# A conditioned decoder layer on eight cores: RMSNorm moved from whole stages to single tiles, transposed in bf16

## The chip, the cores and the metric

The kernel runs on the eight cores of one Trainium2 chip. The metric is the device time in microseconds of the slowest core. No data goes between the cores: each one takes half of one sequence (4096 positions, 32 tiles of 128) of a batch of four, and one tile ahead of it.

## The reference

One decoder layer with model width 1024 and feed-forward width 2816. Each of its three sub-layers, and the end, starts from an RMSNorm; the three in the layer are followed by a shift and a scale that come from a conditioning vector.

```
h = modulate(rms_norm(x, g1), sh1, sc1);  x = x + 0.5 * gt1 * swiglu(h, w1_gu, w1_down)
h = modulate(rms_norm(x, g2), sh2, sc2);  proj = h @ w_in          # b, c, u, q, k, v, z_conv, z_attn
    y_conv = (b * short_conv(c * u)) @ w_conv_proj
    y_attn = sliding_window_attention(rope(q), rope(k), v, sinks) @ w_attn_proj   # window 128, 16 heads, 4 kv heads
    x = x + gt2 * ((sigmoid(z_conv) * y_conv + sigmoid(z_attn) * y_attn) @ w_out)
h = modulate(rms_norm(x, g3), sh3, sc3);  x = x + 0.5 * gt3 * swiglu(h, w2_gu, w2_down)
return rms_norm(x, g_final)

rms_norm(x, g) = x * rsqrt(mean(x * x) + 1e-6) * g        modulate(h, sh, sc) = h * (1 + sc) + sh
```

## The kernel before, in words

A core works through its 32 tiles in five groups of 7, 7, 6, 6 and 6. In group 0 the first FFN and the mixer's key side also do the tile ahead (slot 0), so that they have 8 tiles there; everything else has the group's own. For each group the order is `ffn` (first), `mixer`, `ffn` (second), `final`. The residual of the group stays in SBUF in fp32 (`xres`, one tile of 128 positions by 1024 a slot). What the projections read is `hT`, bf16, the normalised input transposed, with the model dimension on the partitions.

**Order of the work.** There is no planner. `E(engine, fn, reads, writes)` adds an operation to one list, `Tracker` derives from the keys which earlier operations it depends on, and `finalize` turns the list into one stream for each engine in the order of the list, with a semaphore wait ahead of an operation where one is needed. An engine executes its stream in order. So the place at which the Python code emits an operation decides what stands in front of it and behind it on its engine.

**Norm.** `norm_to_hT` (L340) does all tiles of the group at the head of a sub-layer. `rstd_for` (L324) takes a Square with a row sum for every tile on ScalarE (L329), then once for all tiles a scale on VectorE (L332), a square root on ScalarE (L335) and a reciprocal on VectorE (L337). Then for each tile: VectorE scales the tile in fp32 into one of two buffers `xn` (L345), TensorE transposes it in eight pieces of 128x128 in fp32 into two PSUM banks (L351), and the eight pieces are evicted with the gain and the shift applied, in turn by ScalarE (L360) and VectorE (L365). All eight write the key `("hT", t)`, so that each waits for the one before it.

**FFN.** Two halves of 11 slabs. A slab is a DMA of 512 KB of fp32 weights into one of three bf16 `ring` buffers (L245, on GpSimd's queue), 16 matmuls a chunk of up to 512 positions (L396), a Silu on ScalarE (L401) and a product on VectorE (L403). After 11 slabs the half's down-projection runs tile by tile: 22 matmuls into two PSUM banks (L413), then VectorE multiplies each bank by the gate (L419) and adds it to the residual (L422). The down weights `wdhb` (L386) are loaded on GpSimd's queue at the third slab, in three parts, and wait until the previous user of the buffer is done.

**Mixer.** Eight slabs of 768 KB for the convolution branch (L478), gated projections, queries, keys and values, attention, a second gated projection, and an output projection tile by tile: 16 matmuls (L559), then the same two steps on VectorE (L565, L568).

**Final.** `final` (L733) does `rstd_for` over the group, then for each tile one operation on VectorE into `xn` (L741) and a store on SyncE's queue (L744). `load_x` (L747) then issues the loads of the next group's tiles into `xres` on the same queue (L753), and the next group's `ffn` begins with its norm. GpSimd's stream before holds DMA issues only: the first three slabs of the next sub-layer are issued as soon as their ring buffers are free.

Of the kernel before, what the change touches and what calls it, by code (L numbers as in the profile page):

```python
# [7 lines left out]
F32 = mybir.dt.float32  # L8
# [5 lines left out]
D = 1024  # L14
# [125 lines left out]
class Builder:  # L140
# [37 lines left out]
    def alloc(self, es):  # L178
# [14 lines left out]
        self.xn = sb("xn", [128, 2, D], F32)  # L193
# [105 lines left out]
    def ada_finish(self, n):  # L299
# [9 lines left out]
        for k in range(8):  # L309
            E("dve", lambda e, k=k: e.tensor_scalar(out=self.xn[:, 0, k * 128:(k + 1) * 128], in0=self.idf[:],  # L310
                                                    scalar1=self.modcol[:, c0 + 16 + k:c0 + 17 + k], scalar2=gsc,
                                                    op0=ALU.mult, op1=ALU.mult),
              reads=mrd + ["idf"], writes=[("xn", 0)])
        for half in range(2):
# [3 lines left out]
                rhs=self.xn[:, 0, half * 512:(half + 1) * 512], start=True, stop=True),  # L318
              reads=["ones", ("xn", 0)], writes=[("ps", b)])
# [4 lines left out]
    def rstd_for(self, slots):  # L324
        E = self.E
        a, b = slots[0], slots[-1] + 1
        for t in slots:
            E("dve", lambda e, t=t: e.memset(self.stat[:, 0, t:t + 1], 0.0), writes=[("ss", t)])  # L328
            E("act", lambda e, t=t: e.activation(out=self.ybf[:], in_=self.xres[:, t, :], func=AF.Square,  # L329
                                                 accum_out=self.stat[:, 0, t:t + 1]),  # L330
              reads=[("x", t), ("ss", t)], writes=[("ss", t), ("ybf", 0), ("ybf", 1)])
        E("dve", lambda e: e.tensor_scalar(out=self.stat[:, 1, a:b], in0=self.stat[:, 0, a:b],  # L332
                                           scalar1=1.0 / D, scalar2=EPS, op0=ALU.mult, op1=ALU.add),
          reads=[("ss", t) for t in slots], writes=[("rstd", t) for t in slots])
        E("act", lambda e: e.activation(out=self.stat[:, 1, a:b], in_=self.stat[:, 1, a:b], func=AF.Sqrt),  # L335
          reads=[("rstd", t) for t in slots], writes=[("rstd", t) for t in slots])
        E("dve", lambda e: e.reciprocal(out=self.stat[:, 1, a:b], in_=self.stat[:, 1, a:b]),  # L337
          reads=[("rstd", t) for t in slots], writes=[("rstd", t) for t in slots])

    def norm_to_hT(self, slots, n):  # L340
        E = self.E
        self.rstd_for(slots)
        for t in slots:
            xi = self.rr("xn", [0, 1])
            E("dve", lambda e, t=t, xi=xi: e.tensor_scalar(out=self.xn[:, xi, :], in0=self.xres[:, t, :],  # L345
                                                           scalar1=self.stat[:, 1, t:t + 1], scalar2=None, op0=ALU.mult),
              reads=[("x", t), ("rstd", t)], writes=[("xn", xi)])
            b0 = self.rr("psT", [4, 6])
            for k in range(8):
                bb = b0 + k // 4  # L350
                E("pe", lambda e, k=k, bb=bb, xi=xi: e.transpose(  # L351
                    out=self.ps[:, bb * 512 + (k % 4) * 128: bb * 512 + (k % 4 + 1) * 128],
                    in_=self.xn[:, xi, k * 128:(k + 1) * 128], identity=self.idf[:]),
                  reads=[("xn", xi), "idf"], writes=[("ps", bb)])
            for k in range(8):
                bb = b0 + k // 4
                src = self.ps[:, bb * 512 + (k % 4) * 128: bb * 512 + (k % 4 + 1) * 128]
                dst = self.hT[:, k, t * 128:(t + 1) * 128]
                if k % 2 == 0:
                    E("act", lambda e, src=src, dst=dst, k=k: e.activation(  # L360
                        out=dst, in_=src, func=AF.Identity, scale=self.gs[:, 2 * n, k:k + 1],
                        bias=self.gs[:, 2 * n + 1, k:k + 1]),
                      reads=[("ps", bb), ("gs", 2 * n), ("gs", 2 * n + 1)], writes=[("hT", t)])
                else:
                    E("dve", lambda e, src=src, dst=dst, k=k: e.tensor_scalar(  # L365
                        out=dst, in0=src, scalar1=self.gs[:, 2 * n, k:k + 1], scalar2=self.gs[:, 2 * n + 1, k:k + 1],
                        op0=ALU.mult, op1=ALU.add),
                      reads=[("ps", bb), ("gs", 2 * n), ("gs", 2 * n + 1)], writes=[("hT", t)])

    def ffn(self, g, fi, lo, extra=None):  # L370
# [4 lines left out]
        self.norm_to_hT(slots, n)  # L375
        chunks = self.nchunks(lo, ns)
        actT = self.R
        for hh in range(2):
# [30 lines left out]
            for t in slots:  # L409
# [7 lines left out]
                for oh, b in ((0, b0), (1, b1)):  # L417
# [7 lines left out]
                      reads=[tk, ("x", t)], writes=[("x", t)])  # L425

# [11 lines left out]
    def mixer(self, g):  # L438
# [8 lines left out]
        self.norm_to_hT(list(range(lo, ns)), 1)  # L447
# [107 lines left out]
        for t in range(1, ns):  # L555
# [7 lines left out]
            for oh, b in ((0, b0), (1, b1)):  # L563
# [6 lines left out]
                    in1=tp, op=ALU.add), reads=[tk, ("x", t)], writes=[("x", t)])  # L570

# [161 lines left out]
    def final(self, g):  # L733
        E = self.E
        cfg = self.cfg
        ns = cfg.groups[g] + 1
        tile0 = sum(cfg.groups[:g])
        self.rstd_for(list(range(1, ns)))
# [230 lines left out]
```

How the kernel before makes its waits and increments, by code:

```python
            def replay(eng, name):  # L803
                mysem = sems[("E", name)]
                for item in streams[name]:
                    if item[0] == "wait":
                        eng.wait_ge(sems[item[1]], item[2])
                    else:
                        op = item[1]
                        ins = op.fn(eng)
                        if op.dma_sem is not None:
                            ins.then_inc(sems[("D", op.dma_sem)], 16)
                        elif op.needed:
                            ins.then_inc(mysem, 1)
```

## Time and profile before

| | us |
|---|---|
| runs shown: median of two | 5317.52 |
| the two runs | 5130.44 and 5504.59 |
| profiled execution, its own time | 5102.75 |
| span of its slowest core (core 2) | 5101.2 |
| spans of all eight cores | 5056.2 to 5101.2 |
| TensorE matmul busy / weight loads | 3687.2 (72%) / 2077.4 (41%) |
| VectorE / ScalarE / GpSimd busy | 1963.4 (38%) / 1211.4 (24%) / 261.1 (5%) |

The device time of a run is its slowest core's. The profiled execution is one run, and everything that is read from the trace belongs to that run. Matmuls are pipelined, so a busy TensorE is not one at its peak. The number under PEclk in a row of stretches is the share of full speed (2.4 GHz) at which TensorE was clocked in it: 0.50 is 1.2 GHz. The DMA share is that of the core's 16 DMA engines. Every time in a row is in microseconds from the span's start, and L with a number is a line of the kernel before.

### The profile page before, as it was taken

Reading aid. Unit: us, or ns where it says so; the run is one execution under the profiler, and the core shown is the slowest. Engines: PE = TensorE matmul, PEld = TensorE weight load, DVE = VectorE, ACT = ScalarE, POOL = GpSimd, SP = SyncE. Lnnn points to the kernel's source line nnn. Section 1 sums busy time; section 2 is a strip of 40 time slices with the busy share of each in tenths; the row PEclk is TensorE's granted clock in tenths of the full one; section 3 lists DMA queues with packets and bytes.
Section 4 is the critical chain, followed back from the end, with each engine's and each line's share of the span. In section 5 each row is a group of like instructions: output and inputs, shape, how many; then the busy total and the mean of one; then the engine's idle time right before and its main releaser. Section 6 shows DMA issues by size and latency. Waiting matters only on the chain.

```text
span 5101.2 us, 61814 instructions; the slowest of 8 cores (5056.2 to 5101.2 us)
## 1 busy us (share of the span) xinstructions
PE 3687.2 (72%) x21469; PEld 2077.4 (41%) x21776; DVE 1963.4 (38%) x3639; ACT 1211.4 (24%) x2650; POOL 261.1 (5%) x498
## 2 busy tenths in 40 slices
PE   1776984696796947795968479496956858686677
PEld 1333443343443533443435345253533434444444
DVE  1123555422234454232344542324454233345533
ACT  1102116211202063212021621211153121213321
POOL 0000000000000000000000000000000000000000
PEclk8887995798797958897989589698967979897788
DMA  5652340345342402244425035352413444343233
GB/s 112 116 93 48 61 71 1 56 75 112 62 75 52 82 15 53 49 73 116 84 55 91 1 68 96 93 98 55 82 26 56 81 113 81 57 80 51 34 69 81
DMA packets 83535, 353.72 MB, mean 69 GB/s; under 512 B 10016, under 2 KB 10144, under 8 KB 77472
## 3 DMA queue, kind: packets, MB, share of 16 engines
q0 software_dynamic: 71136, 309.89, 35.3%
q1 hardware_dynamic: 12096, 39.86, 2.1%
q8 instruction: 182, 2.98, 0.2%
q14 instruction: 121, 0.99, 0.1%
HBM read 642.79 MB, written 16.78 MB: 129 GB/s over the span
## 4 chain that ended last, share of the span: by engine, by line
PE 60%; DVE 13%; ACT 12%; issue 7%; DMA 7%; DVEq 0%; ACTq 0%; SPq 0%; POOL 0%; POOLq 0%
PE ps L396 22%; PE ps L413 12%; PE ps L478 5%; ACT P L663 5%; PE ps L584 4%; PE ps L515 4%; DMA ring<-wgu 4%; PE ps L588 4%; ACT hT L360 3%; DVE ast L654 3%; PE ps L351 2%; DVE hT L365 2%; PE ps L531 2%; PE ps L559 2%; ACT ybf L329 2%
## 5 line engine op out<-in xcount | busy, mean ns | idle before, releaser
L396 PE MATMUL ps<-hT,ring 128*128 128x512 bf16 (+2 forms) x6918 | 1281.5, 347 | 71.2 <-DMA ring<-wgu 63.1
L396 PEld LDWEIGHTS ps<-hT,ring 128*128 128x128 bf16 x7040 | 700.4, 100 | 650.3 <-issue 133.1
L351 PE MATMUL ps<-idf,xn 128*128 128x128 f32 x784 | 190.1, 424 | 711.4 <-DVE xn L345 711.4
L403 DVE TENSOR_TENSOR R<-tmp,ps 128x512 bf16<-128x512 f32 (+2 forms) x440 | 258.6, 588 | 1058.5 <-PE ps L396 1045.1
L413 PE MATMUL ps<-wdhb,R 128*128 128x512 bf16 x2798 | 616.1, 379 | 3.3
L401 ACT ACTIVATE tmp<-ps 128x512 f32<-128x512 f32 (+2 forms) x440 | 227.6, 517 | 1418.6 <-PE ps L396 1387.6
L351 PEld LDWEIGHTS ps<-idf,xn 128*128 128x128 f32 x784 | 153.7, 223 | 750.3 <-issue 750.3
L413 PEld LDWEIGHTS ps<-wdhb,R 128*128 128x128 bf16 x2860 | 279.9, 98 | 333.9
L478 PE MATMUL ps<-hT,ring 128*128 128x512 bf16 (+2 forms) x1880 | 354.3, 346 | 60.1 <-DVE R L500 54.3
L365 DVE TENSOR_SCALAR hT<-ps,gs 128x128 bf16<-128x128 f32 x392 | 160.7, 410 | 400.1 <-ACT hT L360 393.0
L675 PE MATMUL ps<-idb,P 128*128 128x128 bf16 x1024 | 125.9, 300 | 241.4 <-ACT P L663 241.4
L663 ACT ACTIVATE P<-Sm,ast 128x256 bf16<-128x256 f32 x512 | 259.6, 507 | 125.4 <-DVE ast L657 39.8
L419 DVE TENSOR_TENSOR tmp<-ps,bc 128x512 f32<-128x512 f32 x260 | 178.9, 688 | 284.9 <-PE ps L413 284.9
L360 ACT ACTIVATE hT<-ps,gs 128x128 bf16<-128x128 f32 x392 | 179.3, 457 | 445.9 <-PE ps L351 253.5
L478 PEld LDWEIGHTS ps<-hT,ring 128*128 128x128 bf16 x1920 | 188.1, 99 | 226.7 <-issue 80.0
L329 ACT ACTIVATE ybf<-xres 128x1024 bf16<-128x1024 f32 x130 | 137.3, 1056 | 572.6 <-DVE stat L328 464.6
L584 PE MATMUL ps<-R,ring 128*128 128x512 bf16 (+2 forms) x1240 | 246.4, 342 | 28.3 <-DVE R L500 8.3
L588 PE MATMUL ps<-hT,ring 128*128 128x512 bf16 (+2 forms) x1280 | 250.4, 339 | 0.0
L515 PE MATMUL ps<-hT,ring 128*128 128x512 bf16 (+2 forms) x1260 | 221.4, 336 | 1.1
L654 DVE TENSOR_REDUCE ast<-Sm 128x4 f32<-128x1024 f32 x128 | 156.2, 1220 | 144.9 <-ACT P L663 138.8
L675 PEld LDWEIGHTS ps<-idb,P 128*128 128x128 bf16 x1024 | 95.8, 136 | 268.8 <-issue 268.8
L245 POOL DMA_DIRECT2D ring<-wgu x220 | 116.2, 528 | 1707.5 <-PE ps L396 1480.6
(89 smaller groups left out, 3022.1 us busy)
## 6 DMA issues: line engine op xcount, KB each, us to landing
ring<-wgu POOLq DMA_DIRECT2D x220, 512.0 KB, 5.3
wdhb<-wdh POOLq DMA_DIRECT2D x40, 1024.0 KB, 12.1
ring<-wcv POOLq DMA_DIRECT2D x40, 768.0 KB, 7.0
ring<-wcp POOLq DMA_DIRECT2D x40, 512.0 KB, 5.1
ring<-wq POOLq DMA_DIRECT2D x40, 512.0 KB, 5.1
ring<-wap POOLq DMA_DIRECT2D x40, 512.0 KB, 5.1
ring<-wada POOLq DMA_DIRECT2D x24, 768.0 KB, 10.7
xres<-xin SPq DMA_DIRECT2D x33, 512.0 KB, 7.5
```

The lines of the kernel that those rows point to most:

```text
L351: E("pe", lambda e, k=k, bb=bb, xi=xi: e.transpose(out=self.ps[:, bb * 512 + (k % 4) * 128: bb * 512 + (k % 4 + 1) * 128], in_=self.xn[:, ...
L360: E("act", lambda e, src=src, dst=dst, k=k: e.activation(out=dst, in_=src, func=AF.Identity, scale=self.gs[:, 2 * n, k:k + 1], bias=self.g ...
L365: E("dve", lambda e, src=src, dst=dst, k=k: e.tensor_scalar(out=dst, in0=src, scalar1=self.gs[:, 2 * n, k:k + 1], scalar2=self.gs[:, 2 * n ...
L396: E("pe", lambda e, half=half, b=b, k=k, sv=sv, c0=c0, c1=c1, nn=nn: e.matmul(out=self.bank(b, nn), lhsT=sv[:, k, half * 128:(half + 1) * ...
L403: E("dve", lambda e, tp=tp, bb=bb, nn=nn, jj=jj, c0=c0, c1=c1: e.tensor_tensor(out=actT[:, jj, c0:c1], in0=tp[:, 0:nn], in1=self.bank(bb, ...
L413: E("pe", lambda e, jj=jj, oh=oh, b=b, t=t: e.matmul(out=self.bank(b), lhsT=actT[:, jj, t * 128:(t + 1) * 128], rhs=self.wdh[:, jj, oh * 5 ...
L478: E("pe", lambda e, m=m, b=b, k=k, sv=sv, c0=c0, c1=c1, nn=nn: e.matmul(out=self.bank(b, nn), lhsT=sv[:, k, m * 128:(m + 1) * 128], rhs=se ...
L515: E("pe", lambda e, m=m, b=b, k=k, sv=sv, c0=c0, c1=c1, nn=nn: e.matmul(out=self.bank(b, nn), lhsT=sv[:, k, m * 128:(m + 1) * 128], rhs=se ...
L584: E("pe", lambda e, k=k, by=by, sv=sv, c0=c0, c1=c1, nn=nn: e.matmul(out=self.bank(by, nn), lhsT=sv[:, k, 0:128], rhs=Y[:, k, c0:c1], star ...
L588: E("pe", lambda e, k=k, bz=bz, sv=sv, c0=c0, c1=c1, nn=nn: e.matmul(out=self.bank(bz, nn), lhsT=sv[:, k, 128:256], rhs=self.hT[:, k, c0:c ...
L654: E("dve", lambda e, si=si, kg=kg, negm=negm: e.tensor_reduce(out=negm[:, 4 * kg:4 * kg + 4], in_=self.Sm[:, si, :, :], axis=AX.X, op=ALU. ...
L663: E("act", lambda e, si=si, hh=hh, h=h, negm=negm, rsum=rsum: e.activation(out=self.P[:, si, hh, :], in_=self.Sm[:, si, hh, :], func=AF.Ex ...
```

## The change

`norm_to_hT` and its stage are gone. `norm_tile(t, n)` does one tile, and it is emitted inside the sub-layer before: after the eviction of tile t in the second down-projection of the first FFN (for the mixer), in the mixer's output projection (for the second FFN), and in the second down-projection of the second FFN (for the next group's first FFN). In the last place it comes behind `final_tile(g, t)`, which normalises and stores tile t, and `load_x_tile(g + 1, t)`, which loads the next group's tile into the slot. The first group's norm stays ahead of everything, tile by tile. Group 1 has one tile more than group 2, so that its last tile is only finished and stored.

Within a tile, the scaled tile is written in bf16, the eight transposes are bf16 and fill one PSUM bank, VectorE multiplies all of it by the gain in one operation into a new fp32 buffer `nt`, and GpSimd adds the shift in one operation and writes `hT`. The output of `final_tile` also goes through `nt`. The Square's main output goes to a buffer of its own, `junk`, in place of `ybf`. `ntmp` goes from 6 to 5 buffers. The setup's gate broadcast uses `nt` in place of `xn`.

```diff
-        self.xn = sb("xn", [128, 2, D], F32)
+        self.xn = sb("xn", [128, 2, D], BF16)
+        self.nt = sb("nt", [128, 2, D], F32)
+        self.junk = sb("junk", [128, D], BF16)
...
-    def rstd_for(self, slots):
...
-    def norm_to_hT(self, slots, n):
...
+    def rstd_tile(self, t):
+        E = self.E
+        E("dve", lambda e: e.memset(self.stat[:, 0, t:t + 1], 0.0), writes=[("ss", t)])
+        E("act", lambda e: e.activation(out=self.junk[:], in_=self.xres[:, t, :], func=AF.Square,
+                                        accum_out=self.stat[:, 0, t:t + 1]),
+          reads=[("x", t), ("ss", t)], writes=[("ss", t)])
...
+    def norm_tile(self, t, n, banks=(0, 1, 2, 3)):
+        E = self.E
+        self.rstd_tile(t)
+        xi = self.rr("xn", [0, 1])
+        E("dve", lambda e: e.tensor_scalar(out=self.xn[:, xi, :], in0=self.xres[:, t, :],
+                                           scalar1=self.stat[:, 1, t:t + 1], scalar2=None, op0=ALU.mult),
+          reads=[("x", t), ("rstd", t)], writes=[("xn", xi)])
+        bb = self.rr("psT", list(banks))
+        pv = self.bank_bf(bb)
+        for k in range(8):
+            E("pe", lambda e, k=k: e.transpose(out=pv[:, k * 128:(k + 1) * 128], in_=self.xn[:, xi, k * 128:(k + 1) * 128],
+                                               identity=self.idb[:]),
+              reads=[("xn", xi), "idb"], writes=[("ps", bb)])
+        ni = self.rr("nt", [0, 1])
+        ntv = self.nt[:, ni, :].rearrange("p (k c) -> p k c", k=8)
+        E("dve", lambda e: e.tensor_tensor(out=ntv, in0=pv.rearrange("p (k c) -> p k c", k=8),
+                                           in1=self.gs[:, 2 * n, :].unsqueeze(2).to_broadcast([128, 8, 128]), op=ALU.mult),
+          reads=[("ps", bb), ("gs", 2 * n)], writes=[("nt", ni)])
+        E("pool", lambda e: e.tensor_tensor(out=self.hT[:, :, t * 128:(t + 1) * 128], in0=ntv,
+                                            in1=self.gs[:, 2 * n + 1, :].unsqueeze(2).to_broadcast([128, 8, 128]), op=ALU.add),
+          reads=[("nt", ni), ("gs", 2 * n + 1)], writes=[("hT", t)])
...
-        self.norm_to_hT(slots, n)
...
+                if hh == 1 and after_tile is not None:
+                    after_tile(t)
...
-        self.norm_to_hT(list(range(lo, ns)), 1)
...
+            if after_tile is not None:
+                after_tile(t)
...
-    def final(self, g):
...
-    def load_x(self, g):
...
+    def final_tile(self, g, t):
+        E = self.E
+        tile0 = sum(self.cfg.groups[:g])
+        self.rstd_tile(t)
+        oi = self.rr("nt", [0, 1])
+        E("dve", lambda e: e.scalar_tensor_tensor(
+            out=self.nt[:, oi, :], in0=self.xres[:, t, :], scalar=self.stat[:, 1, t:t + 1], in1=self.bc[:, 3, :],
+            op0=ALU.mult, op1=ALU.mult), reads=[("x", t), ("rstd", t), ("bc", 3)], writes=[("nt", oi)])
+        E("sp", lambda e: e.dma_start(out=self.d_out[tile0 + t - 1], in_=self.nt[:, oi, :]),
+          reads=[("nt", oi)], writes=[("out", tile0 + t - 1)], dma_sem="st%d" % oi)
...
+            for t in range(0, cfg.groups[0] + 1):
+                self.norm_tile(t, 0, banks=(4, 5, 6))
...
+                self.ffn(g, 0, lo, extra=extra if g == 0 else None, after_tile=lambda t: self.norm_tile(t, 1))
...
+                self.mixer(g, after_tile=lambda t: self.norm_tile(t, 2))
+                nns = cfg.groups[g + 1] + 1 if g + 1 < ng else 0
+
+                def after_ffn2(t, g=g, nns=nns):
+                    self.final_tile(g, t)
+                    if t < nns:
+                        self.load_x_tile(g + 1, t)
+                        self.norm_tile(t, 0)
+
+                self.ffn(g, 1, 1, after_tile=after_ffn2)
...
-    cfg = Cfg(ntc=32, groups=(7, 7, 6, 6, 6), nring=3, ntmp=6)
+    cfg = Cfg(ntc=32, groups=(7, 7, 6, 6, 6), nring=3, ntmp=5)
```


`rstd_tile` goes on with the same three operations as L332 to L337, each on the one column t. `load_x_tile` is the body of `load_x`'s loop.

## Rows read from the trace of the kernel before

**Rows 1.** The head of the profile's page.

```profile
span 5101.2 us, 61814 instructions; the slowest of 8 cores (5056.2 to 5101.2 us)
...
```

**Rows 2.** Who waited for whom: waiter, released by, us in total, times, longest.

```profile
...
PE ps L351 <- DVE xn L345: 711.4, 98, 50.7
...
```

**Rows 3.** Stretches: us, busy (x) of PE, PEld, DVE, ACT, POOL; PEclk, DMA, GB/s.

```profile
...
74.90:136.10 61.20, 15.52 (x64) 12.83 (x66) 17.61 (x39) 23.97 (x48) 0.00 (x0) 0.52 0.00 1
453.34:516.94 63.60, 15.52 (x65) 12.83 (x66) 20.26 (x51) 23.94 (x47) 0.53 (x1) 0.53 0.17 33
1532.37:1588.16 55.79, 13.58 (x56) 11.26 (x58) 17.98 (x45) 20.97 (x41) 0.53 (x1) 0.53 0.19 38
3476.97:3524.41 47.44, 11.64 (x49) 9.69 (x50) 15.65 (x39) 17.98 (x35) 0.53 (x1) 0.54 0.22 45
3918.60:3966.05 47.45, 11.64 (x48) 9.70 (x50) 15.58 (x39) 17.99 (x35) 1.58 (x3) 0.53 0.31 61
1231.68:1323.28 91.60, 13.79 (x57) 11.26 (x58) 27.26 (x61) 29.21 (x56) 1.58 (x3) 0.52 0.43 123
2289.99:2370.31 80.32, 11.84 (x49) 9.69 (x50) 24.88 (x55) 26.24 (x50) 1.58 (x3) 0.52 0.46 133
3217.83:3296.45 78.62, 11.65 (x50) 9.70 (x51) 23.57 (x53) 25.09 (x48) 1.58 (x3) 0.52 0.47 129
4146.48:4224.71 78.23, 11.64 (x48) 9.69 (x50) 23.55 (x53) 25.09 (x48) 1.58 (x3) 0.52 0.46 129
...
```

**Rows 4.** Timeline, start and length in us, where group 3's second FFN ends.

```profile
...
4146.37 0.69 DVE L419 TENSOR_TENSOR tmp<-ps,bc 128x512 f32<-128x512 f32 x1 [1.86 <-PE ps L413]
...
4149.37 1.06 ACT L329 ACTIVATE ybf<-xres 128x1024 bf16<-128x1024 f32 x1 [31.78 <-DVE stat L328]
...
4156.88 0.17 DVE L332 TENSOR_SCALAR stat<-stat 128x6 f32<-128x6 f32 x1 [7.58 <-ACT ybf L329]
4157.13 1.28 ACT L335 ACT_TABLE_LOAD   x1 [0.35 <-DVE stat L332]
...
4159.03 2.48 DVE L741 SCALAR_TENSOR_TENSOR xn<-xres,stat,bc 128x1024 f32<-128x1024 f32 x2
4160.39 14.89 SPq L744 DMA_DIRECT2D out<-xn  x6
...
```

**Rows 5.** The same timeline further on: reload, norm, first transposes.

```profile
...
4175.37 3.65 SPq L753 DMA_DIRECT2D xres<-xin  x6
...
4180.59 1.06 ACT L329 ACTIVATE ybf<-xres 128x1024 bf16<-128x1024 f32 x1 [21.96 <-DMA xres<-xin]
...
4188.25 0.19 ACT L329 ACTIVATION_READ_ACCUMULATOR ybf<-xres 128x1 f32 x1
...
4190.51 1.94 PE L351 MATMUL ps<-idf,xn 128*128 128x128 f32 x8 [44.03 <-DVE xn L345]
...
4197.09 1.94 PE L351 MATMUL ps<-idf,xn 128*128 128x128 f32 x8 [4.64 <-DVE xn L345]
...
```

**Rows 6.** TensorE's timeline in group 0's attention.

```profile
...
755.90 1.01 PE L675 MATMUL ps<-idb,P 128*128 128x128 bf16 x8 [2.39 <-ACT P L663]
...
```

**Rows 7.** TensorE's timeline in the last down-projection.

```profile
...
5046.40 28.44 PE L413 MATMUL ps<-wdhb,R 128*128 128x512 bf16 x129
```

**Rows 8.** Granted clock by stretch: a wait, the burst behind it, attention.

```profile
...
3400.00:3404.60 4.60, 0.00 (x0) 0.14 (x2) 0.08 (x1) 0.00 (x0) 0.53 (x1) 0.77 1.03 207
3404.60:3409.30 4.70, 4.69 (x11) 1.67 (x11) 0.00 (x0) 0.60 (x1) 0.00 (x0) 0.50 0.72 135
3780.00:3850.00 70.00, 29.58 (x341) 22.63 (x339) 38.58 (x71) 47.52 (x126) 0.00 (x0) 0.55 0.00 1
...
```

**Rows 9.** Transfers: count, KB each, median us from issue to landing.

```profile
...
ring<-wgu POOLq DMA_DIRECT2D x220, 512.0 KB, 5.3
...
ring<-wcv POOLq DMA_DIRECT2D x40, 768.0 KB, 7.0
...
out<-xn SPq DMA_DIRECT2D x32, 512.0 KB, 2.9
...
```

More of the change, by code:

```diff
@@ L317, in ada_finish @@
                 out=self.bank(b), lhsT=self.ones[:],
-                rhs=self.xn[:, 0, half * 512:(half + 1) * 512], start=True, stop=True),
-              reads=["ones", ("xn", 0)], writes=[("ps", b)])
+                rhs=self.nt[:, 0, half * 512:(half + 1) * 512], start=True, stop=True),
+              reads=["ones", ("nt", 0)], writes=[("ps", b)])
             E("act", lambda e, half=half, b=b: e.activation(out=self.bc[:, n, half * 512:(half + 1) * 512],
@@ L322, in ada_finish @@
               reads=[("ps", b)], writes=[("bc", n)])
-    def rstd_for(self, slots):
+    def rstd_tile(self, t):
         E = self.E
[L326 to L332, printed above, removed]
-                                           scalar1=1.0 / D, scalar2=EPS, op0=ALU.mult, op1=ALU.add),
[L334 to L338, printed above, removed]
@@ L340, in norm_to_hT @@
-    def norm_to_hT(self, slots, n):
-        E = self.E
[L342 to L368, printed above, removed]
@@ L371, in ffn @@
+    def ffn(self, g, fi, lo, extra=None, after_tile=None):
         E = self.E
@@ L436, in rope_evac, with mixer @@
         return t1, k1, t2, k2
-    def mixer(self, g):
+    def mixer(self, g, after_tile=None):
         E = self.E
@@ L762, in build @@
             self.setup()
-            if cfg.stop >= 1:
-                self.load_x(0)
-                for l in range(8):
-                    self.ada_load(l)
-                self.ada_finish(0)
+            ng = len(cfg.groups)
+            for t in range(0, cfg.groups[0] + 1):
+                self.load_x_tile(0, t)
+            for l in range(8):
+                self.ada_load(l)
+            self.ada_finish(0)
+            for t in range(0, cfg.groups[0] + 1):
+                self.norm_tile(t, 0, banks=(4, 5, 6))
             pending = list(range(8, N_ADA_LOADS))
@@ L777, in extra @@
                         self.ada_finish(2)
-            for g in range(len(cfg.groups)):
+            for g in range(ng):
                 lo = 0 if g == 0 else 1
-                if cfg.stop < 2 + 3 * g:
-                    break
-                if g > 0:
-                    self.load_x(g)
-                self.ffn(g, 0, lo, extra=extra if g == 0 else None)
-                assert not pending
-                if cfg.stop < 3 + 3 * g:
-                    break
-                self.mixer(g)
-                if cfg.stop < 4 + 3 * g:
-                    break
-                self.ffn(g, 1, 1)
-                self.final(g)
+                ns = cfg.groups[g] + 1
+                self.ffn(g, 0, lo, extra=extra if g == 0 else None, after_tile=lambda t: self.norm_tile(t, 1))
+                assert not pending
+                self.mixer(g, after_tile=lambda t: self.norm_tile(t, 2))
[6 more added lines that the diff above has]
+                self.ffn(g, 1, 1, after_tile=after_ffn2)
+                for t in range(ns, nns):
+                    self.load_x_tile(g + 1, t)
+                    self.norm_tile(t, 0)
             self.E("sp", None, reads=[("out", i) for i in range(cfg.ntc)])
```

33 lines of the change are left out of this document (12 added, 21 removed).

## The prediction

> **What bounds the kernel now.** I read the list of waits first, then the stretches between sub-layers, then the timeline inside one, and last the granted clock. TensorE is the engine that sets the time, and one of its waits stands out: 711.4 us in 98 pieces ahead of the norm's transposes [rows 2]. The stretches [rows 3] say what a whole boundary costs, from the last matmul of one sub-layer to the first of the next. I call them A (first FFN to mixer), B (mixer to second FFN) and C (second FFN to next group). A is 63.6 with eight tiles, 55.8 with seven and 47.4 with six (one of three alike stands): 261.7 in all. B is 47.45 with six; its two of seven tiles I take as the 55.8 of A: 254.0. The four C are 91.6, 80.3, 78.6 and 78.2: 328.7. Together 844 us, and in them TensorE does only transposes, at about half clock. A tile passes every 6.6 us (4190.51 to 4197.09 [rows 5]), because its eight evictions follow one another.
>
> The change can earn at most these 844 us. It earns them only if TensorE has something else to do meanwhile, so the question is what stands behind the new transposes in its stream.
>
> **The order on TensorE.** `after_tile(t)` is called before the matmuls of tile t+1 are emitted. TensorE's stream is therefore: matmuls of t, transposes of t (which wait for the whole norm of t), matmuls of t+1. The wait is not removed but cut into one for each tile, and queued behind it are the matmuls that should have hidden it. That is my step one.
>
> **The wait of one tile at A and B.** From the end of the last matmul (4146.48, the start of that stretch in rows 3) to the Square is 2.9, four evictions on VectorE [rows 4]. The Square and its sum take 1.06 + 0.19 with 0.1 of overlap: 1.15. From the end of a Square (4188.25 + 0.19) through scale, root, reciprocal and the scaled tile to the transpose is 2.05 [rows 5]. Sum 6.1. Eight bf16 transposes take 1.0 [rows 6], where fp32 ones took 1.94 [rows 5]. So 7.1 a tile. The new multiply (VectorE) and add (GpSimd) run beside the next tile's matmuls, 28.44 / 6 = 4.7 us in the down-projection [rows 7] and 16/22 of that in the mixer; without that cover they would cost what the fill below charges.
>
> **The clock.** A wait of under 5 us ended at a granted clock of 0.77 on average and the burst behind it ran at 0.50 for 4.7 us, eleven matmuls [rows 8]: about 2.3 us lost. The new waits are longer, with transposes in them. I charge 2.0 for each tile but the first of a stage. The ends: 0, if the clock holds, and 22 x 0.21 = 4.7 in the FFN (3.4 in the mixer), if the whole burst runs at 1.2 GHz.
>
> This bears on a rule of the Trainium skill (TensorE: Matmul & The Clock Gate, HAM oscillation — how this bites in real kernels): short runs of matmuls with a wait between each start cold every time. By it a burst no longer than the recovery would be cold throughout. That result is rival 2.
>
> **The fill after a stage.** GpSimd's stream used to hold DMA issues only, so that three slabs of the next sub-layer were there in time. Now they stand behind the last tile's add. After the last transposes come the multiply on VectorE, about 1.3 like the one operation of this width with two inputs (4159.03 to 4160.39 [rows 4]), the add, and a slab: 5.3 for an FFN, 7.0 for the convolution [rows 9]. No row has an elementwise operation on GpSimd. The nearest is that same 1.3 on VectorE; I take it as value and low end, and four times it as a guess at the high end. With 0.3 of handovers: 8.2, and 9.9 at A. Each stage also pays one table load for the root, 1.28 [rows 4].
>
> For that add the Trainium skill (GPSIMD Engine Reference, Elementwise — side-by-side cycle accounting) gives 4497 ns for 2048 fp32 elements, an estimate of 2.25 us here; by it the sum would be some 12 us higher. No row here tests it.
>
> **C.** `load_x_tile` and the next group's norm come for each tile too, and tile t's load must wait until tile t has been finished. The chain of one tile: evictions 2.9, Square 1.15, then 0.97 to the final operation (4156.88 to 4159.03 less the table load, and 0.1), 1.36 to the store's issue [rows 4], 0.6 until SyncE issues the load behind it (3.65 / 6), the load, Square again 1.15, 2.05, transposes 1.0. For the load: the first of six landed 5.2 after its issue [rows 5]. I take 5.0, because it has only one store beside it; ends 2.9, a store of the same size [rows 9], and 8. Sum 16.2 a tile. Before, one latency was paid for the whole group.
>
> **The sum.**
> - A: 33 x 7.1 + 28 x 2.0 + 5 x (1.28 + 9.9) = 346; before 262; +84.
> - B: 32 x 7.1 + 27 x 2.0 + 5 x (1.28 + 8.2) = 329; before 254; +75.
> - C: 25 x 16.2 + 21 x 2.0 + 4 x 1.28 + 3 x 8.2 = 477; before 329; +148. (Group 1's last tile has no successor; its slabs are there in time.)
> - Down weights: they are now queued right behind the first three slabs, and slab four comes after them, as it does in second halves today, where it costs the wait of rows 8. Nine FFN stages; the empty queue absorbs part of it, so 2 each, ends 0 and 5: +18.
> - Start: 61.2 [rows 3] becomes 8 x 5.8 + 1.3 + 5.3 = 53, since each tile's multiply comes before the next one's Square: -8.
> - End: from 5046.4 [rows 7] to the end at 5101.2 is 54.8. Without transposes TensorE isn't held; VectorE takes 6.4 a tile: 4.7 + 38.3 + 1.3 + 2.9 = 47: -8.
> - Nothing: `junk` and `ntmp` 5. No Square waits for `ybf` in the rows read, and of five buffers two are in use in the evictions; the products beside the matmuls hide a late one, at most 1 us a slab if they don't, which I leave to the upper end.
>
> Together +309 on the profiled execution's 5102.75 (its span [rows 1] is 1.6 less; the median of the two runs shown is 4% more, the faster one 0.5%): **5412 us**, 6% slower.
>
> **Rivals.**
> 1. *TensorE isn't held* (faster). The transposes of t would be overtaken by the matmuls of t+1, and A and B would keep only their fills, table loads, and VectorE as the bound: about 5.3 a tile against 4.7 and 3.4, 0.6 x 33 + 1.9 x 32 = 81. A and B cost 56 + 47 + 81 = 184 in place of 516; C stays, since VectorE's own stream waits for the load there. With -332, +148, +18 and -16: 4920. It decides once A and B leave TensorE less than about 2.5 us of wait and slow clock a tile (it breaks even at 4), against the 9.1 of my sum. For it speaks only that the work fits in time; against it the 98 waits of rows 2, behind which slabs lay ready and nothing went ahead. 7%.
> 2. *The clock stays low in every burst.* 49 x 2.7 + 27 x 1.4 = +170: 5580. For it: attention, with short bursts, has a mean clock of 0.55 over 70 us [rows 8]. Against: the burst of rows 8 is back within 4.7 us. 20%.
> 3. *The cheap ends.* The clock holds (-152), loads land in 3.5 (-38), down weights free (-18): 5204. Against: in each stretch of rows 3 the clock is near half. With half of these it is 5310. 15%, of which 6 lie within 2% of now.
> 4. *Dearer than forecast*, GpSimd at four times or the store delaying every load by 8: over 5640. 8%.
>
> My forecast, 5345 to 5510 by the middles of the ends, has 50%. The range 5235 to 5640 takes in rivals 2 and most of 3. A measurement of this kernel tells 2% from no change: slower by over 2% is 0.87, within 2% 0.06, faster 0.07.
>
> **What would show it.** Before each tile's bf16 transposes at A and B TensorE idles about 6 us on the scaled tile, and about 15 at C; total idle there some 33 x 6.1 + 32 x 6.1 + 25 x 15.2 = 777 us, where it was 711. The clock in the second down-projections and in the output projection is between 0.5 and 0.8 where it was 1.00. After each stage GpSimd's add is followed by a wait of TensorE for the first slab. The prediction is wrong if transposes come while the next tile's matmuls run, or if the x load at C takes under 2 us.

## The result, and the profile after

The changed kernel is slower: its time is 1.064 times that of the kernel before, 95% interval [1.056, 1.072]. The profiled execution took 5421.05 us against 5102.75; the forecast was 5412. The medians of all runs, 5523.5 (11) and 5235.9 (10), hold runs in which the cores of one die were slowed; every comparison here leaves those cores out, and "of one die" means the slowest core of the die that was not slowed.

The page's head, for the line of [rows 1]:

```profile
span 5419.5 us, 61161 instructions; the slowest of 8 cores (5368.0 to 5419.5 us)
...
```

The list of waits (waiter, released by, us in total, times, longest), for [rows 2]:

```profile
...
PE ps L350 <- DVE xn L344: 803.8, 98, 16.7
...
PE ps L387 <- DMA ring<-wgu: 182.5, 36, 11.2
...
PE ps L470 <- DMA ring<-wcv: 55.0, 5, 12.3
...
```

The wait ahead of the transposes has not become smaller but larger: 803.8 us in the same 98 pieces, where it was 711.4. The longest piece is 16.7 in place of 50.7: it was cut up, not removed. 37 us of it are the eight waits at the kernel's start; in the three kinds of stage it is 767, where the forecast had 777. The second line was 63.1 us before, and the third did not exist.

TensorE's timeline (start, length, then the idle time ahead and what ended it) in stretch A of group 3, for the fourth row of [rows 3]:

```profile
...
3662.25 4.91 PE L404 MATMUL ps<-wdhb,R 128*128 128x512 bf16 x22
3674.38 1.01 PE L350 MATMUL ps<-idb,xn 128*128 128x128 bf16 x8 [7.21 <-DVE xn L344]
3675.18 7.40 PE L404 MATMUL ps<-wdhb,R 128*128 128x512 bf16 x22
...
3743.49 1.01 PE L350 MATMUL ps<-idb,xn 128*128 128x128 bf16 x8 [5.87 <-DVE xn L344]
3754.70 9.93 PE L470 MATMUL ps<-hT,ring 128*128 128x512 bf16 x48 [10.20 <-DMA ring<-wcv]
...
```

Between two bursts of 22 matmuls stand 5.87 to 7.2 us of idling, then eight transposes, 0.8 us until the next burst. The first burst took 4.91 us, the later ones 7.0 to 7.4. After the last transposes TensorE waits 10.2 us for a slab.

All engines in the first tile of C of group 3, for [rows 4, 5]:

```profile
...
4370.10 0.69 DVE L410 TENSOR_TENSOR tmp<-ps,bc 128x512 f32<-128x512 f32 x1 [4.04 <-PE ps L404]
...
4373.10 1.06 ACT L329 ACTIVATE junk<-xres 128x1024 bf16<-128x1024 f32 x1 [8.03 <-DVE stat L328]
...
4374.58 1.28 ACT L335 ACT_TABLE_LOAD   x1 [0.34 <-DVE stat L332]
...
4376.53 1.28 DVE L732 SCALAR_TENSOR_TENSOR nt<-xres,stat,bc 128x1024 f32<-128x1024 f32 x1 [0.18 <-DVE stat L337]
...
4377.88 0.34 SPq L735 DMA_DIRECT2D out<-nt  x1
4378.32 0.38 SPq L740 DMA_DIRECT2D xres<-xin  x1
4382.57 1.06 ACT L329 ACTIVATE junk<-xres 128x1024 bf16<-128x1024 f32 x1 [6.49 <-DMA xres<-xin]
...
4385.74 1.01 PE L350 MATMUL ps<-idb,xn 128*128 128x128 bf16 x8 [15.54 <-DVE xn L344]
...
```

Evictions from 4370.10, the Square at 4373.10, the table load, the final operation at 4376.53, the store and the load of x at 4377.88 and 4378.32, the second Square 4.25 us after that, transposes at 4385.74. TensorE idled 15.5 here. It idled 14.1 to 14.3 in the next three tiles, which have no table load, and 15.3 and 15.5 in the last two, whose loads of x took 5.3 us to land and not 4.0 to 4.3.

The granted clock (length, busy of PE, PEld, DVE, ACT, POOL, then PEclk, DMA share, GB/s) in the first burst, the wait behind it, the second burst, and a burst of C, for [rows 8]:

```profile
...
3662.25:3667.16 4.91, 4.91 (x24) 2.06 (x21) 0.46 (x2) 0.00 (x0) 0.00 (x0) 1.00 0.00 0
3667.16:3674.38 7.22, 0.01 (x2) 0.03 (x2) 3.71 (x8) 2.64 (x4) 0.00 (x0) 0.69 0.00 0
3675.18:3682.58 7.40, 7.40 (x24) 2.65 (x22) 1.33 (x2) 0.00 (x0) 1.89 (x1) 0.66 0.00 0
4386.55:4393.20 6.65, 6.65 (x24) 2.54 (x22) 1.27 (x2) 0.00 (x0) 1.89 (x1) 0.73 0.00 0
...
```

A burst behind a wait starts at 1.2 GHz and gets back to 2.4 within itself: 0.66 and 0.73 on average, where the first one had 1.00. So it is in all 77 bursts of the three kinds of stage: each has 0.50 in its first 0.4 us and 1.00 in its last.

To see where the time went, all traces are cut at the first matmul of each stage's last part. A runs from the first FFN's second down-projection to the convolution's first matmul, B from the output projection to the second FFN, C from the second FFN's second down-projection to the next group's first FFN (so each holds its own projection, 28.5 us in A and C of six tiles and 20.7 in B). "FFN slabs" are the twenty stretches from a half's first slab to its down-projection. Sums in us, of one core of each run. The cores of a run differ by up to 58 us, and the one taken is the slowest of those compared or within 4 us of it:

| kernel | A (5) | B (5) | C (4) | FFN slabs (20) | span |
|---|---|---|---|---|---|
| before | 419 | 363 | 452 | 1407 | 5101 |
| after | 502 | 431 | 588 | 1455 | 5420 |
| e1_lag | 383 | 361 | 590 | 1453 | 5237 |
| e2_c_staged | 499 | 429 | 425 | 1453 | 5258 |
| e3_fill | 439 | 376 | 559 | 1453 | 5270 |
| e4_form | 379 | 323 | 402 | 1447 | 5001 |
| e5_prefetch | 442 | 384 | 557 | 1467 | 5291 |
| e6_form_prefetch | 324 | 272 | 358 | 1472 | 4867 |
| e10_add_dve | 442 | 382 | 584 | 1418 | 5275 |
| e8_spread | 501 | 434 | 586 | 1342 | 5306 |
| e7_pipe | 191 | 185 | 216 | 1564 | 4615 |
| e9_pipe2 | 208 | 201 | 230 | 1439 | 4541 |

After minus before: A +84, B +67, C +136, FFN slabs +48. In the last the second halves give back 14 us and the nine first halves behind a stage's end take 64 more. With six tiles four of them take 66 us each, where it was 58.5. The fifth, behind group 1's last tile, takes 71: its first slabs are there 2.4 us after the burst ahead of them, but slab four is waited for 11.2 us.

### The profile page after: what moved, and what is told of

It reads as the page before. It is cut to its first block, busy times and chain, and to the rows that moved or that the text cites. A ratio compares the mean times of both kernels' runs of the same rounds, so it can differ in the third digit from the quotient of the medians.

```text
span 5419.5 us, 61161 instructions; the slowest of 8 cores (5368.0 to 5419.5 us)
## 1 busy us (share of the span) xinstructions
PE 3775.9 (70%) x21776; PEld 2034.1 (38%) x21776; DVE 1968.0 (36%) x3565; ACT 1055.8 (19%) x2368; POOL 446.6 (8%) x596
## 4 chain that ended last, share of the span: by engine, by line
PE 57%; DVE 14%; DMA 12%; ACT 10%; issue 7%; DVEq 1%; SPq 0%; ACTq 0%; POOL 0%; POOLq 0%
PE ps L387 19%; PE ps L404 12%; DMA ring<-wgu 7%; PE ps L470 5%; ACT P L657 5%; PE ps L578 4%; PE ps L507 4%; PE ps L582 4%; ACT junk L329 3%; PE ps L551 3%; DVE ast L648 2%; DMA xres<-xin 2%; PE ps L523 2%; PE ps L350 2%; DVE tmp L410 2%
## 5 line engine op out<-in xcount | busy, mean ns | idle before, releaser
L387 PE MATMUL ps<-hT,ring 128*128 128x512 bf16 (+2 forms) x7040 | 1307.0, 349 | 182.5 <-DMA ring<-wgu 182.5
L404 PE MATMUL ps<-wdhb,R 128*128 128x512 bf16 x2860 | 724.5, 418 | 2.7 <-DVE tmp L410 2.5
L350 PE MATMUL ps<-idb,xn 128*128 128x128 bf16 x784 | 99.2, 307 | 803.8 <-DVE xn L344 803.8
L404 PEld LDWEIGHTS ps<-wdhb,R 128*128 128x128 bf16 x2860 | 304.1, 107 | 396.7 <-issue 129.1
L470 PE MATMUL ps<-hT,ring 128*128 128x512 bf16 (+2 forms) x1920 | 358.6, 348 | 108.7 <-DMA ring<-wcv 55.0
L350 PEld LDWEIGHTS ps<-idb,xn 128*128 128x128 bf16 x784 | 75.9, 138 | 848.8 <-issue 848.8
L329 ACT ACTIVATE junk<-xres 128x1024 bf16<-128x1024 f32 x130 | 137.4, 1057 | 1205.4 <-DVE stat L328 1032.7
L358 POOL TENSOR_TENSOR hT<-nt,gs 128x1024 bf16<-128x1024 f32 x98 | 185.6, 1894 | 1535.8 <-DVE nt L355 1403.9
L582 PE MATMUL ps<-hT,ring 128*128 128x512 bf16 (+2 forms) x1280 | 250.6, 339 | 0.0
L507 PE MATMUL ps<-hT,ring 128*128 128x512 bf16 (+2 forms) x1280 | 222.5, 336 | 0.0
L413 DVE TENSOR_TENSOR xres<-xres,tmp 128x512 f32<-128x512 f32 x260 | 179.9, 692 | 27.8 <-DVE tmp L410 0.9
## 6 DMA issues: line engine op xcount, KB each, us to landing
wdhb<-wdh POOLq DMA_DIRECT2D x40, 1024.0 KB, 14.3
ring<-wada POOLq DMA_DIRECT2D x24, 768.0 KB, 10.5
```

The source lines that it names most:

```text
L329: E("act", lambda e: e.activation(out=self.junk[:], in_=self.xres[:, t, :], func=AF.Square, accum_out=self.stat[:, 0, t:t + 1]), reads=[(" ...
L350: E("pe", lambda e, k=k: e.transpose(out=pv[:, k * 128:(k + 1) * 128], in_=self.xn[:, xi, k * 128:(k + 1) * 128], identity=self.idb[:]), r ...
L387: E("pe", lambda e, half=half, b=b, k=k, sv=sv, c0=c0, c1=c1, nn=nn: e.matmul(out=self.bank(b, nn), lhsT=sv[:, k, half * 128:(half + 1) * ...
L404: E("pe", lambda e, jj=jj, oh=oh, b=b, t=t: e.matmul(out=self.bank(b), lhsT=actT[:, jj, t * 128:(t + 1) * 128], rhs=self.wdh[:, jj, oh * 5 ...
L470: E("pe", lambda e, m=m, b=b, k=k, sv=sv, c0=c0, c1=c1, nn=nn: e.matmul(out=self.bank(b, nn), lhsT=sv[:, k, m * 128:(m + 1) * 128], rhs=se ...
L507: E("pe", lambda e, m=m, b=b, k=k, sv=sv, c0=c0, c1=c1, nn=nn: e.matmul(out=self.bank(b, nn), lhsT=sv[:, k, m * 128:(m + 1) * 128], rhs=se ...
```

## The experiments

**e1_lag.** Transposes, multiply and add of tile t behind the matmuls of t+1, at A and B.

```diff
 def norm_tile(...):                # up to the scaled tile as before
+    if lag:
+        self.pend.append((t, n, xi, banks))
+        return
...
                           reads=wkeys + [("R", jj, t)], writes=[("ps", b)])
+                self.flush_back()          # transposes, multiply and add of the tile before
```

> The changed kernel with one thing moved: at A and B the transposes, the multiply and the add of tile t are emitted behind the matmuls of tile t+1 instead of ahead of them (the last tile's at the end of the stage). C is left as it is. Theory (TensorE is held in order by the transposes): the wait of 5.9 us and the slow clock behind it leave A and B; what remains is VectorE's own chain, evictions 2.9, Square 1.15, scale to scaled tile 1.8, multiply 1.35, about 7.3 us a tile against 13.7 (A) and 11.8 (B). 33 x 6.4 + 32 x 4.5 = 355 less: about 5070 us, no slower than the kernel before. Rival (the place in TensorE's stream does not matter, the cost is in the chain of operations itself or in the slabs): within 50 us of 5420.

Measured: 1.027 times the kernel before [1.025, 1.028], 5232 to 5239 us. The rival falls: moving only the place in the streams (of the multiply and the add too, on VectorE and GpSimd) took 183 us off the span, A and B 119 and 70, and both are now no slower than before the change. The size was half of what was expected. Its timeline at A of group 3:

```profile
...
3543.91 9.66 PE L416 MATMUL ps<-wdhb,R 128*128 128x512 bf16 x44
3556.04 1.01 PE L362 MATMUL ps<-idb,xn 128*128 128x128 bf16 x8 [2.47 <-DVE xn L345]
3556.85 6.06 PE L416 MATMUL ps<-wdhb,R 128*128 128x512 bf16 x22
3565.66 0.73 PE L362 MATMUL ps<-idb,xn 128*128 128x128 bf16 x8 [2.74 <-DVE xn L345]
3566.18 6.52 PE L416 MATMUL ps<-wdhb,R 128*128 128x512 bf16 x22
...
```

A tile takes some 9.4 us, not 7.3: some 2.5 us of wait on the scaled tile, and bursts of 6.1 to 6.6. VectorE has the multiply of t ahead of the evictions of t+1, and the multiply waits for transposes that come behind the matmuls of t+1: here transposes at 3556.04, the multiply at 3557.23, the evictions from 3558.37. The sum had left that handover out.

**e2_c_staged.** C as before the change: all final tiles, all loads, then the norms.

```diff
...
-                self.ffn(g, 1, 1, after_tile=after_ffn2)
+                self.ffn(g, 1, 1)
+                for t in range(1, ns):
+                    self.final_tile(g, t)
+                for t in range(1, nns):
+                    self.load_x_tile(g + 1, t)
+                for t in range(1, nns):
+                    self.norm_tile(t, 0)
```

> The changed kernel with C undone: after the second FFN all final tiles, then all loads of x, then the norms of the next group tile by tile in the new form; A and B as in the change. Theory (at C each tile pays one load of x in TensorE's stream): a C stretch with its down-projection goes from 139 us to about 28.5 + 2.9 + 6 x 3.5 + 5 + 6 x 5.6 + 9 = 100, over four stretches 150 less: about 5270 us. Rival (C costs no more than the evictions and norms that it holds anyway, A and B carry the loss): within 50 us of 5420.

Measured: 1.032 [1.030, 1.034], 5261 to 5269 us. C went from 588 to 425, 41 us a stretch, and A and B hardly moved; that is the whole 162 us of the span. The loads and final tiles cost in TensorE's stream what the trace says; undone, C is even 27 less than before, which leaves the new form of the tile as the cause.

**e3_fill.** Matmuls without use in the waits (and three PSUM banks for the transposes in place of four).

```diff
+        for i in range(fill):              # 24 at A and B, 60 at C
+            E("pe", lambda e: e.matmul(out=self.bank(3), lhsT=self.idb[:], rhs=self.wdh[:, 0, 0:512], start=True, stop=True),
+              reads=["idb", ("wdh", 0)], writes=[("ps", 3)])
```

> The changed kernel with matmuls that do no work added to TensorE's stream ahead of each tile's transposes, 24 at A and B (5.2 us at full clock, inside the wait of 5.9) and 60 at C (13 us, inside the wait of 14.2); they write a PSUM bank nobody reads. Theory (each wait lets the granted clock fall, and the burst behind it pays about 2 us): the bursts of the second down-projection and of the output projection run at clock 1.00, 2.0 to 2.3 x 76 = about 150 less: 5270 us. Rival (the bursts are slow for another reason, the memory behind them or the start of a burst): 5420 or more, with the clock at 1.00 and the bursts still at 7 us.

Measured: 1.034 [1.032, 1.036], 5271 to 5277 us. TensorE does 3000 more matmuls and the kernel is 150 us faster. A of group 3 (L348 are the added matmuls, L407 the down-projection):

```profile
...
3579.56 0.61 PE L353 MATMUL ps<-idb,xn 128*128 128x128 bf16 x8 [2.15 <-DVE xn L344]
3580.00 4.91 PE L407 MATMUL ps<-wdhb,R 128*128 128x512 bf16 x22
3584.75 5.34 PE L348 MATMUL ps<-wdhb,idb 128*128 128x512 bf16 x24
3590.78 0.61 PE L353 MATMUL ps<-idb,xn 128*128 128x128 bf16 x8 [0.69 <-DVE xn L344]
...
```

The burst is back at 4.91 us, at a clock of 1.00, and a tile takes 11.2 us where it took 13.7. A is 63 less, B 55, C 29. So the slow bursts were the clock, about 2 us each.

**e4_form.** The staged kernel before, with the new form of a tile's norm alone (the bodies of `norm_tile` in the place of L345 to L365, with `nt` and five `tmp` buffers).

> The kernel before, with its norm in a stage of its own, and only the form of a tile's norm changed: scaled tile in bf16, eight bf16 transposes into one bank, one multiply of the full width on VectorE, one add on GpSimd. Theory (the eight evictions that wait for one another are what makes a tile 6.4 us, and GpSimd's adds delay the slabs): a tile passes every 2.3 us, 98 x 4.1 = 400 less, and the slabs behind the adds give back 14 x 9 + 50: about 4880 us. Rival (the form brings little, and all that the change could earn is in the interleaving): within 60 us of 5100.

Measured: 0.980 [0.979, 0.982], 4999 to 5003 us. The rival falls: the form alone makes the kernel 2% faster. Less than expected, since a tile passes every 3.2 us and not 2.3:

```profile
...
3410.05 1.01 PE L352 MATMUL ps<-idb,xn 128*128 128x128 bf16 x8 [13.87 <-DVE xn L346]
3413.20 1.01 PE L352 MATMUL ps<-idb,xn 128*128 128x128 bf16 x8 [2.14 <-DVE xn L346]
...
3437.46 3.15 PE L474 MATMUL ps<-hT,ring 128*128 128x512 bf16 x7 [10.31 <-DMA ring<-wcv]
```

VectorE has the scaled tile of t+1 behind the multiply of t, which waits for TensorE (transposes at 3410.05, multiply at 3411.17, next scaled tile at 3412.31): again one in-order handover. The last row shows the other half of the loss, 10.3 us for a slab behind the adds.

**e5_prefetch.** The changed kernel, first three slabs of the next sub-layer issued ahead of the stage's last part.

```diff
+        self.prefetch([self.d_wgu[1][j] for j in range(3)], 8 * 256)     # mixer; likewise in ffn
         wkeys = [("wdh", p) for p in range(3)]
```

> The changed kernel with the first three slab loads of the next sub-layer emitted on GpSimd's queue ahead of the down-projection (or output projection) at the end of a stage, so ahead of the adds; all else as in the change. Theory (slabs queued behind the last add cost the wait at the stage's start, 8.8 to 10.2 us less the multiply's and add's own 3, and crowd slab four and the down weights): 14 x 6 + about 50 in the first halves less: about 5290 us. Rival (the slabs' lateness is covered by the last tile's multiply and add, or the down weights are late for another reason): 5380 or more.

Measured: 5294 to 5320 us, of one die in each of five runs, 126 to 100 below the change. The whole gain is in A, B and C (60, 47, 31). The FFN slabs did not fall (1467 against 1455): that part of the expectation was wrong, the slabs' place in the queue is not what lengthens the first halves.

**e6_form_prefetch.** Both at once in the staged kernel.

> The kernel before with the tile's new form in its own stage, and the first three slabs emitted ahead of the adds as in the run before. A tile passes every 3.2 us there and the stage's first matmuls wait about 10 us for a slab. Theory: the 10 us shrink to the last tile's multiply and add or less, and first halves give back about 5 us each: 14 x 7 + 50 off 5000, about 4850 us. Rival (the slabs are not what is waited for): 4950 or more.

Measured: 4868 us in one run, and 4867 to 4879 of one die in four others, against 5094 to 5105 of the kernel before on the same chip; some 134 below e4_form, which ran on another chip with the same times of the kernel before. A six-tile A is 59.4 where it was 75.9.

**e10_add_dve.** The shift's add on VectorE.

```diff
-        E("pool", lambda e: e.tensor_tensor(out=self.hT[:, :, t * 128:(t + 1) * 128], in0=ntv,
+        E("dve", lambda e: e.tensor_tensor(out=self.hT[:, :, t * 128:(t + 1) * 128], in0=ntv,
```

> The changed kernel with the shift's add on VectorE instead of GpSimd, so that GpSimd's queue holds DMA issues only, as before the change. Theory (what the add costs is its place in GpSimd's queue, ahead of the slabs and of the down weights): the wait for the first slab, 8.8 to 10.2 us, goes to the multiply's and add's own 2.5 or less, 14 x 7, and the first halves go back from 66 to 59, 9 x 7: about 5260 us. Rival (the slabs and down weights are late because the down-projection's end is, not because of the queue): 5400 or more.

Measured: 1.032 [1.026, 1.038], 5265 to 5277 us. A and B fall by 61 and 48 and the first halves go back to 58.5: it was the add's place in GpSimd's queue. C did not gain. The last two tiles of C of group 2, all engines (SPq and POOL issue transfers):

```profile
...
3394.87 0.38 SPq L740 DMA_DIRECT2D xres<-xin  x1
3400.18 1.06 ACT L329 ACTIVATE junk<-xres 128x1024 bf16<-128x1024 f32 x1 [7.54 <-DMA xres<-xin]
...
3410.58 1.59 POOL L377 DMA_DIRECT2D wdhb<-wdh  x3 [113.70 <-PE ps L404]
...
3416.81 0.40 SPq L740 DMA_DIRECT2D xres<-xin  x1
...
3430.21 1.06 ACT L329 ACTIVATE junk<-xres 128x1024 bf16<-128x1024 f32 x1 [15.63 <-DMA xres<-xin]
...
```

The load of x issued at 3394.87 was used after 5.3 us; the one issued at 3416.81, 6 us behind the down weights, which are now free of the adds, after 13.4. It is the same in the C of groups 0 and 3: there and here the last load takes 13 to 17 us to land, and every other load in C 3.9 to 5.6. Group 1's last tile loads nothing. What the start of the next stage gained (31 us of waits for the first slab in the four C, now none), the last tile's load gave back (27 us). The Trainium skill (DMA: Bandwidth & Descriptors, Issuing engines are not separate DMA queues) states that transfers run on the same engines and interleave, whichever engine issues them. The trace agrees: here SyncE issued the one and GpSimd the other.

**e8_spread.** The changed kernel with the down weights in three places, one part behind each of the third, fifth and seventh slab.

```diff
                 if jj == 2:
                     self.gid += 1
-                    for part, (a, b_) in enumerate([(0, 4), (4, 8), (8, 11)]):
+                if jj in (2, 4, 6):
+                    ...
```

> The changed kernel with one thing moved: the three parts of the down weights are issued at the third, fifth and seventh slab of a half instead of all three at the third. In the change every first half takes about 66 us like the second halves, where before it took 58.5. Theory (down weights queued as one block ahead of slab four make TensorE wait about 5 us and then run slowly): both halves go to 58 to 60 us, 20 halves x 5 to 6 less, about 5310 us. Rival (a shortage of transfer rate over the whole half, whatever the order): halves stay at 64 to 66, 5420.

Measured: 1.041 [1.035, 1.047], 5307 to 5340 us. Both kinds of half fell, first ones from 66 to 59.6, second ones from 64.3 to 57.2. The rival falls: nothing but the order of the same bytes was changed. TensorE in the second FFN of group 3:

```profile
...
4134.48 60.23 PE L388 MATMUL ps<-hT,ring 128*128 128x512 bf16 x352 [9.71 <-DMA ring<-wgu]
4194.55 28.65 PE L405 MATMUL ps<-wdhb,R 128*128 128x512 bf16 x132
4223.04 57.15 PE L388 MATMUL ps<-hT,ring 128*128 128x512 bf16 x350
```

The burst of 352 matmuls is whole, where the change has a wait of 4.97 us behind the third slab (shown below).

**e7_pipe.** The interleaving in an order that no stream should wait for. It is more than one edit. The core of it, in words:

- Steps of a tile: Square and root behind its evictions; reciprocal and scaled tile (now on ScalarE) ahead of the evictions of t+1; transposes, multiply and add behind the matmuls and evictions of t+2.
- At C: final operation, store and load of x one tile later; the new x starts on the same steps two tiles later.
- At a stage's end: what the first chunk of the next stage needs, then its first matmuls, then the rest.
- The slabs are issued ahead as in e5_prefetch, and the root takes the scale and the epsilon itself.

> Interleaving with the waits taken out of the in-order streams: the Square of tile t behind its own evictions, the reciprocal and the scaled tile (now on ScalarE) ahead of the evictions of t+1, the transposes, the multiply and the add behind the matmuls of t+2; at C the final operation and the load of x one tile later, the Square of the new x two later, its transposes four or five later; what is pending at a stage's end is emitted behind the first matmuls of the next stage; the root takes scale and epsilon itself; slabs prefetched. Theory (only the order in the streams made the change slow): A and B leave about 13 to 18 us of the 47, C about 25 of the 78, so 5100 less 34 x 5, 30 x 5 and 50 x 4, about 4580 us. Rival (VectorE's load beside the output projections and at C sets the time, or the clock falls anyway): 4750 or more.

Measured: 4600 and 4617 us, against 5094 to 5105 of the kernel before on the same chip: 9.6% faster. TensorE at A of group 3:

```profile
...
3121.98 0.61 PE L368 MATMUL ps<-idb,xn 128*128 128x128 bf16 x8
3122.42 4.91 PE L467 MATMUL ps<-wdhb,R 128*128 128x512 bf16 x22
3127.17 0.61 PE L368 MATMUL ps<-idb,xn 128*128 128x128 bf16 x8
3127.62 4.91 PE L467 MATMUL ps<-wdhb,R 128*128 128x512 bf16 x22
...
3137.56 0.61 PE L368 MATMUL ps<-idb,xn 128*128 128x128 bf16 x8
3145.21 7.69 PE L538 MATMUL ps<-hT,ring 128*128 128x512 bf16 x24 [7.04 <-POOL hT L376]
3152.74 1.05 PE L368 MATMUL ps<-idb,xn 128*128 128x128 bf16 x16
3159.06 12.80 PE L538 MATMUL ps<-hT,ring 128*128 128x256 bf16 x72 [5.27 <-POOL hT L376]
...
```

No wait is left between the bursts, which are at 4.91 us. The stage's ends remain, 7.0 and 5.3 us for GpSimd's add of the tiles that the next chunk needs. A and B gained more than expected (228 and 178 against the kernel before, where 170 and 150 were expected); the FFN slabs grew by 156, because they now hold those waits. Against e6_form_prefetch, which has the tile's form and the slabs ahead but its norm in a stage of its own, it is 250 to 270 us less: that is what the interleaving itself, with the work moved to ScalarE, brings.

**e9_pipe2.** e7_pipe with the spread weights, and transposes, multiply and add ahead of the evictions.

> The pipelined version with two things moved: the down weights spread over slabs three, five and seven, and a tile's transposes, multiply and add ahead of the evictions of the tile two later, not behind them. Theory: 20 halves x 5 and 14 stage starts x 3 less than 4600, about 4460 us. Rival (the granted clock, 0.81 in long full stretches of the pipelined version, takes back what TensorE's waits give): 4560 or more.

Measured: 4559 us, and 4539 to 4543 of one die in five other runs; e7_pipe's fastest was 4600, on another chip. About 1% less, where 3% were expected. The halves gave 125 us, more than the 100 expected; the second ones what e8_spread showed (64 to 57.6). Moving the transposes gave nothing: A, B and C are 18, 16 and 14 us longer. In A of group 3 TensorE now waits 1.75 us once between two bursts for VectorE's evictions, and 8.2 us at the end in place of 7.0. That this is due to evictions that stand behind a multiply is argued, not tested by itself. The time is the one that the rival named, but not for its reason: on the core of the table the granted clock was 0.50 or 1.00 throughout, and nowhere 0.81.

## Why the prediction was right

The mechanism was right in all its parts but one, the down weights, and the sum was closer than its terms. By its own steps:

| term | forecast | measured |
|---|---|---|
| A | +84 | +84 |
| B | +75 | +67 |
| C | +148 | +136 |
| first halves (down weights) | +18 | +64 |
| start | -8 | -6 |
| end | -8 | -7 |
| second halves, convolution, rest | 0 | -20 |
| sum | +309 | +318 |

**The order on TensorE** was the decisive step, and e1_lag shows it: the same instructions one place later, 183 us less. Rival 1, in which TensorE isn't held, is not what this change does; e7_pipe shows that an order without those waits exists, though e7_pipe changes more than the order.

**The wait of a tile.** 6.1 forecast, 5.9 measured; transposes 1.0 against 0.8. At C 15.2 forecast and 14.6 measured on average (14.0 in the shortest), because most loads of x landed after 4.0 to 4.6 us and not 5.0, and SyncE issues them 0.44 behind the store and not 0.6. Over 25 tiles that is some 20 us less; the waits for slabs behind C, 31 us where the sum had 25, give part of it back, and so C is 12 us below its term. That A was met to the microsecond is in part luck: its waits and transposes came out 13 us lower, its waits for slabs 5 higher, and a down-projection cut into bursts costs 0.16 us more a tile, 5 in all.

**The clock.** 2.0 forecast; measured 2.0 a burst at A, 1.7 at B and 1.8 at C on average, single ones 0.9 to 2.6. That is 141 us, where the sum had 152, and e3_fill, without it, is 147 us less in A, B and C. Most of what B lacks is here: 46 us in place of 54. Rival 2 was wrong: every burst gets back to full clock within itself (0.59 to 0.83 on average, not 0.50). Bursts in the output projection alternate between 4.5 and 5.7 us in group 3 at the same wait of 5.87 to 6.15; why is open. The rule of the Trainium skill that was cited (TensorE: Matmul & The Clock Gate, HAM oscillation) is borne out for the cold start of each burst. Bursts that stay cold throughout, which the prediction drew from it as rival 2, do not occur here, not even in the output projection, whose bursts take only 3.6 us at full clock.

**The fill.** 9.9 and 8.2 forecast behind the last transposes, 10.2 and 8.8 measured in group 3 (10.2 to 12.3 and 8.5 to 10.5 over all groups). GpSimd's add takes 1.89 us (98 of them, 1.888 to 1.897): the row of VectorE taken for it, 1.3, was too low. The Trainium skill's figure (GPSIMD Engine Reference, Elementwise), 2.25 as scaled there, was too high by 0.36; the measurement decides. Multiply 1.22; slab 5.5 from issue to first matmul, 6.8 for the convolution.

**The down weights: the term that was mis-sized.** "The empty queue absorbs part of it, so 2 each" was an argument without a row. GpSimd's queue after B of group 3, in the change:

```profile
...
4198.61 1.89 POOL L358 TENSOR_TENSOR hT<-nt,gs 128x1024 bf16<-128x1024 f32 x1 [10.33 <-DVE nt L355]
4200.45 1.63 POOL L247 DMA_DIRECT2D ring<-wgu  x3
4202.05 1.61 POOL L377 DMA_DIRECT2D wdhb<-wdh  x3
4213.50 0.53 POOL L247 DMA_DIRECT2D ring<-wgu  x1 [9.83 <-PE ps L387]
...
```

and TensorE's timeline there:

```profile
...
4205.98 17.38 PE L387 MATMUL ps<-hT,ring 128*128 128x512 bf16 x96 [8.84 <-DMA ring<-wgu]
4228.32 44.14 PE L387 MATMUL ps<-hT,ring 128*128 128x512 bf16 x256 [4.97 <-DMA ring<-wgu]
...
```

In the kernel before, the same place of the queue:

```profile
...
3919.14 1.58 POOL L386 DMA_DIRECT2D wdhb<-wdh  x3 [20.13 <-PE ps L559]
...
```

Before, the three parts were issued at 3919.14, as soon as the projection was done, and had the whole norm, 47 us, to land. After, they stand behind the last add, right behind the first three slabs, and slab four, issued at 4213.50, lands behind them: 4.97 us of wait, and then 2 us of slow clock. Nothing is absorbed; a first half now costs what a second half always has, 64 to 66. That is 7.1 us for each of the nine stages, above even the upper end of 5. e5_prefetch shows that the slabs are not the cause, e10_add_dve that the add's place is (58.5), and e8_spread that it is the block of transfers ahead of slab four. The second halves' 14 us, gained in groups 0 and 1, have no experiment and stay open. The errors, +46 here and -37 elsewhere (C -12, B -8, the rest -20, start and end +3), nearly cancel, so that the sum came within 9 us is luck.

## What to carry to other kernels

Interleaving hides nothing if the moved work sits ahead, in an in-order stream, of the work that is to hide it: write down for each engine what stands behind the new wait, and place each step of a tile behind the next tile's (or the one after's) main work. Count every queue that a step is put into, the ones that only issue transfers above all: the 1.9 us adds on GpSimd cost some 145 us by what they pushed back. And try the parts of a change alone: here the tile's new form was a gain of 2%, with the slabs ahead 4.5%, hidden under the order's loss.

## What was unexpected

A large block of transfers ahead of a small one that is needed soon costs TensorE about 5 us and a clock drop in each of twenty halves, and e8_spread's second halves, 7 us shorter, suggest that the kernel before pays it in ten of them too (not run there); putting two slabs between its parts is worth 114 us of the changed kernel's span. And the clock: in one down-projection of e7_pipe, with no wait in it, 132 matmuls took 34.7 us and not 28.5. The granted clock there, and in a full stretch 70 us later:

```profile
...
3003.56:3038.22 34.66, 34.66 (x134) 14.36 (x132) 13.81 (x21) 0.00 (x0) 0.53 (x1) 0.81 0.10 16
3107.73:3121.98 14.25, 14.25 (x69) 6.44 (x67) 5.92 (x12) 4.32 (x6) 0.53 (x1) 1.00 0.40 73
...
```

0.81 over 35 us without a pause is neither 1.2 nor 2.4 GHz, and it was not due to a wait. The clock stood at it from 2940 to 3101, for 158 us, and its cause is open. The Trainium skill (TensorE: Matmul & The Clock Gate, Part 1) tells of a peak-current limit that takes a whole die to 13/16 of the clock. The number agrees, 13/16 being 0.8125. The whole die does not: core 7 has the same level for 161 us, by its own time from 2940 to 3101 too, but cores 4 and 5 of the same die are never at it in this execution, and in the stretch shown they have 1.00 and 0.95. Here the measurement decides.
